# Earlier loads and two tile streams in the input stage; read-back, weight loads and transposes moved around the merge stages

### What does this kernel compute?

```python
def reference(x, c, w_ada, b_ada, g_pre, w_in, w_pool, ...):
    cond = jax.nn.silu(c)
    ...
    for l in range(DEPTH):
        mod = cond @ w_ada[l] + b_ada[l]
        shift, scale, gate = jnp.split(mod, 3, axis=-1)
        h = rmsnorm(x, g_pre[l]) * (1.0 + scale[:, None]) + shift[:, None]

        proj = h @ w_in[l]
        u_a, z_a, shifted, gate_a, gate_b = jnp.split(proj, split_in, axis=-1)

        pooled = causal_multiscale_pool(u_a)
        y_a = jnp.einsum('bsgc,gcd->bsgd', pooled, w_pool[l]).reshape(bsz, s, POOL_WIDTH)
        y_a = y_a * pool_scale[l] * jax.nn.silu(z_a)

        xs = token_shift(shifted, mu_shift[l])
        r, k, v, z_b, w_lo, a_lo = jnp.split(xs, split_shift, axis=-1)
        ...
        o = wkv7(rh, dh, kh, vh, -kk, kk * ah)
        ...
        y_b = (o + bonus.reshape(bsz, s, RWKV_WIDTH)) * jax.nn.silu(z_b)

        merged = (jax.nn.sigmoid(gate_a) * (y_a @ w_br_a[l])
                  + jax.nn.sigmoid(gate_b) * (y_b @ w_br_b[l]))
        out = merged @ w_out[l]

        x = x + gate[:, None] * rmsnorm(out, g_post[l])
    return x
```

### What does the change do?

The tiles of the input stage get their space at the start of the program, and the loads of the small inputs, of four chunks of w_ada and of eight token tiles (before: three buffers) are issued there, ahead of the constants; a barrier after the constants is gone. The norm and the transpose of a token tile become two streams, linked by marks, with two pairs of PSUM banks. The modulation moves into layer 0's main stage as a stream of its own, and the first projection waits for it by column block. hT and the merged tile are stored by blocks of 512 tokens. In the main stage the last two gate tiles of the D stream go to its end; the loads of merge weights are spread over its last 13 tiles; the read-back of the branch outputs becomes a stream of the main stage, each block after the last D group that reads that block of hT. In the merge stage the barrier between its two products is gone, layer 1 loads three quarters of w_out into free space in earlier column groups, the post-norm gain is made during the second column group, and in layer 0 the transposes of a token tile come two tiles late, instead of one. Left out of the diff: two blocks and some lines in which only the indexing of hT changes or the old place of a moved line is shown.

```diff
@@ -551,6 +551,34 @@
     BY = nc.alloc_psum_tensor("pBY", [128, 512], F32).ap()
     POOLB = [("pb%d" % i, pb[i]) for i in range(3)] + [("pbY", BY)]
 
+    NCH, NXT = 4, 8
+    A.reset(HSZ)
+    wch = [A.take([128, 4096], BF16) for _ in range(NCH)]
+    xt = [A.take([128, D], F32) for _ in range(NXT)]
+    xnb0 = [A.take([128, D], BF16) for _ in range(2)]
+    junk0 = A.take([128, D], BF16)
+    assert A.off <= TCAP - 7680 - 256
+
+    def ldc(kt):
+        s_ = kt % NCH
+        for hf in range(2):
+            k.dma("pool", wch[s_][:, hf * 2048:(hf + 1) * 2048],
+                  w_ada[0][kt * 128:(kt + 1) * 128, hf * 2048:(hf + 1) * 2048], "l_wch%d" % s_, w=["wch%d" % s_])
+
+    def ldx(tt_):
+        s_ = tt_ % NXT
+        k.dma("sp", xt[s_], x_in[tt_ * 128:(tt_ + 1) * 128, :], "l_xt%d" % s_, w=["xt%d" % s_])
+
+    k.dma("sp", cT, cT_in, "l_c", w=["cT"])
+    k.dma("sp", msk, msk_in, "l_msk", w=["msk"])
+    k.dma("sp", cnt2, cnt2_in, "l_cnt2", w=["cnt2"])
+    for l in range(2):
+        k.dma("sp", cols[l], cols_in[l], "l_cols%d" % l, w=["cols%d" % l])
+    for i in range(NCH):
+        ldc(i)
+    for i in range(NXT):
+        ldx(i)
+    A.reset(TCAP - 7680 - 256)
     mtmp = A.take([128, 128], F32)
     k.memset(identf, 0.0, ["identf"])
     k.asel(identf, identf, [[-1, 128]], ALU.not_equal, 1.0, 1, ["identf"], ["identf"])
@@ -575,14 +603,9 @@
         k.memset(t_[64:128, 1:2], v_, [kk])
     k.memset(smask, 1.0, ["smask"])
     k.memset(smask.rearrange("p (c j) -> p c j", j=64)[:, :, 0:1], 0.0, ["smask"])
-    k.memset(ssq, 0.0, ["ssq"])
+    k.memset(ssq, 0.0, ["ssq0", "ssq1"])
     k.memset(one16, 1.0, ["one16"])
     k.scan(cnt16, one16, one16, ["one16"], ["cnt16"])
-    k.dma("sp", cT, cT_in, "l_c", w=["cT"])
-    k.dma("sp", msk, msk_in, "l_msk", w=["msk"])
-    k.dma("sp", cnt2, cnt2_in, "l_cnt2", w=["cnt2"])
-    for l in range(2):
-        k.dma("sp", cols[l], cols_in[l], "l_cols%d" % l, w=["cols%d" % l])
     for g in range(4):
         for i, (c_, ck_) in enumerate(((cnt16, "cnt16"), (cnt2, "cnt2"))):
             k.ts1(invc[:, i * 4 + g, :], c_, float(2 ** (g + 1)), ALU.min, [ck_], ["invc"])
@@ -599,7 +622,6 @@
         k.ts1(dcs[l][:, DHKK:DHKK + 8], cols[l][:, CKK:CKK + 8], 0.5, ALU.mult, [ck], [dk])
         k.ts1(dcs[l][:, DNKK:DNKK + 8], cols[l][:, CKK:CKK + 8], -1.0, ALU.mult, [ck], [dk])
         k.ts1(dcs[l][:, DHPS:DHPS + 8], cols[l][:, CPSC:CPSC + 8], 0.5, ALU.mult, [ck], [dk])
-    P.barrier()
 
     def col(l, c):
         return cols[l][:, c:c + 1]
@@ -631,12 +653,12 @@
             for j in range(8):
                 ft = hf * 8 + j
                 k.tr(ptb[:, j, :], xnb[:, ft * 128:(ft + 1) * 128], ident, [xnk, "ident"], [pk])
-            k.cp(hT[:, hf * 8:hf * 8 + 8, tt_ * 128:(tt_ + 1) * 128], ptb[:, 0:8, :], [pk],
+            k.cp(hT[:, tt_ // 4, hf * 8:hf * 8 + 8, tt_ % 4 * 128:tt_ % 4 * 128 + 128], ptb[:, 0:8, :], [pk],
                  ["hT%d" % (tt_ // 4)], eng=("act" if hf else "dve"))
 
     def s1_mod(l, hT, tb):
         for ft in range(NKT):
-            v = hT[:, ft, tb * 512:(tb + 1) * 512]
+            v = hT[:, tb, ft, :]
             if ft % 3 == 2:
                 k.act(v, v, AF.Identity, ["hT%d" % tb, "gsc", "modc%d" % l], ["hTm%d_%d" % (tb, ft)],
                       bias=modc[l][:, ft:ft + 1], scale=gsc[:, ft:ft + 1])
@@ -658,23 +680,7 @@
         return out
 
     def phase0(hT, pre):
-        A.reset(HSZ)
-        NCH = 4
-        wch = [A.take([128, 4096], BF16) for _ in range(NCH)]
-        xt = [A.take([128, D], F32) for _ in range(3)]
-        xnb = [A.take([128, D], BF16) for _ in range(2)]
-        junk = A.take([128, D], BF16)
-        assert A.off <= TCAP - 7680
-
-        def ldc(kt):
-            s_ = kt % NCH
-            for hf in range(2):
-                k.dma("pool", wch[s_][:, hf * 2048:(hf + 1) * 2048],
-                      w_ada[0][kt * 128:(kt + 1) * 128, hf * 2048:(hf + 1) * 2048], "l_wch%d" % s_, w=["wch%d" % s_])
-
         def adamm():
-            for kt in range(NCH):
-                ldc(kt)
             for kt in range(NKT):
                 s_ = kt % NCH
                 for c in range(32):
@@ -686,15 +692,23 @@
             k.tt(modc[0][:, 0:32], BU[:, 0:32], cols[0][:, CB_ADA:CB_ADA + 32], ALU.add, ["pbU", "cols0"], ["modc0"])
             mk_gsc(0)
 
-        def xs_():
+        def xa():
             for tt_ in range(16):
-                s_ = tt_ % 3
-                k.dma("sp", xt[s_], x_in[tt_ * 128:(tt_ + 1) * 128, :], "l_xt%d" % s_, w=["xt%d" % s_])
-                s1_norm(tt_, xt[s_], "xt%d" % s_, junk, xnb[tt_ % 2], "xnb%d" % (tt_ % 2))
-                s1_tr(tt_, xnb[tt_ % 2], "xnb%d" % (tt_ % 2), hT, (("pbFA", FA), ("pbFB", FB)))
-        P.merge_streams(streams(adamm, xs_))
-        for tb in range(4):
-            s1_mod(0, hT, tb)
+                s_ = tt_ % NXT
+                if tt_ >= 2:
+                    P.ctl("need", "xb%d" % (tt_ - 2))
+                s1_norm(tt_, xt[s_], "xt%d" % s_, junk0, xnb0[tt_ % 2], "xnb%d" % (tt_ % 2))
+                if tt_ + NXT < 16:
+                    ldx(tt_ + NXT)
+                P.ctl("mark", "xa%d" % tt_)
+
+        def xb():
+            bks = ((("pbFA", FA), ("pbFB", FB)), (("pbFC", FC), ("pb0", pb[0])))
+            for tt_ in range(16):
+                P.ctl("need", "xa%d" % tt_)
+                s1_tr(tt_, xnb0[tt_ % 2], "xnb%d" % (tt_ % 2), hT, bks[tt_ % 2])
+                P.ctl("mark", "xb%d" % tt_)
+        P.merge_streams(streams(xb, xa, adamm))
         P.barrier(("l_pw", "l_dw", "l_lw", "l_wmvd"))
 
     def main_phase(l, hT, off):
@@ -849,10 +863,13 @@
                     k.dma("pool", wmvu[q * 32:(q + 1) * 32, :], w_mvu[0], "l_wmvu", w=["wmvu"])
             k.memset(cy[:, 0:1], 0.0, ["cy_k"])
             for tb in range(4):
+                if l == 0:
+                    P.ctl("need", "mod%d" % tb)
                 H = Hold()
                 P.ctl("alloc", H)
                 for kt in range(NKT):
-                    k.mm(H.v(W), dw[0][:, kt, :], hT[:, kt, tb * W:(tb + 1) * W], kt == 0, kt == NKT - 1, ["dw0", hk(tb)], [H])
+                    k.mm(H.v(W), dw[0][:, kt, :], hT[:, tb, kt, :], kt == 0, kt == NKT - 1,
+                         ["dw0", hk(tb)] + (["hTm%d_%d" % (tb, kt)] if l == 0 else []), [H])
                 shift_evict(H, f_r, "f_r", col(l, CMU_LO), dc(l, DOMU_LO), cy[:, 0:1], "cy_k", tb, tb % 2)
                 P.ctl("free", H)
                 k.act(tw[0:64, tb * W:(tb + 1) * W], f_r[0:64, :], AF.Tanh, ["f_r"], ["tw"])
...
@@ -1286,7 +1303,8 @@
                     P.ctl("free", H)
                     k.stt(f_y, f_y, col(l, CLB + p), bon, ALU.add, ALU.add, ["f_y", ck, "bon" + sk], ["f_y"])
                     k.stt(yo[yi], f_y, 0.5, z2, ALU.mult, ALU.mult, ["f_y", "z2" + sk], ["yo%d" % yi])
-                    k.dma("sp", yabT[HF + p * 128:HF + (p + 1) * 128, tb * W:(tb + 1) * W], yo[yi], "s_yo%d" % yi, r=["yo%d" % yi])
+                    k.dma("sp", yabT[HF + p * 128:HF + (p + 1) * 128, tb * W:(tb + 1) * W], yo[yi], "s_yo%d" % yi, r=["yo%d" % yi],
+                          w=["yb%d" % tb])
                 P.ctl("mark", "B%d" % si)
 
         ditems = []
@@ -1303,10 +1321,11 @@
                         k.tt(dst, BU[:, 96:112], cols[la][:, CB_ADA + q * 16:CB_ADA + (q + 1) * 16], ALU.add, ["pbU", "cols%d" % la], [mk_])
                     else:
                         k.tt(dst, BU[:, 96:112], dst, ALU.add, ["pbU", mk_], [mk_])
-        for c in range(32):
-            ditems.append(("g", c, 0))
+        gates = [("g", c, 0) for c in range(32)]
+        ditems += gates[:30]
         for g in range(4):
             ditems += [("u", g, 0), ("u", g, 1), ("z", g, 0), ("z", g, 1)]
+        ditems += gates[30:]
 
         def dload(i):
             kind, a_, b_ = ditems[i]
...
@@ -1412,10 +1431,11 @@
                     dt_ = 2 * a_ + b_
                     k.stt(st[q], H.v(W), dc(l, DHPS + dt_), sA[:, 0:W], ALU.mult, ALU.mult, [H, dk, "sA"], ["st%d" % q])
                     P.ctl("free", H)
-                    k.dma("sp", yabT[dt_ * 128:(dt_ + 1) * 128, tsl], st[q], "s_st%d" % q, r=["st%d" % q])
+                    k.dma("sp", yabT[dt_ * 128:(dt_ + 1) * 128, tsl], st[q], "s_st%d" % q, r=["st%d" % q], w=["ya%d" % tb])
                 P.ctl("mark", "De%d" % n)
 
-        def run(pf):
+        def run(pf_):
+            pf, ldy = pf_
             lists = streams(*(f for i_, f in enumerate((sB1,sF,sB2,sE1,sE2,sP2,sP1,sA_,sD2,sD1)) if ONLY is None or i_ in ONLY))
 
             def keys(ls):
@@ -1429,10 +1449,30 @@
 
             def sS():
                 P.ctl("need", "B%d" % (NSI - 1))
-                pf(sorted(scan_keys))
+                last = {}
+                for n, i, kind, a_, b_, tb, part in dgroups():
+                    last[i] = n
+                for j, ld in enumerate(pf(sorted(scan_keys))):
+                    P.ctl("need", "De%d" % last[len(ditems) - 13 + j])
+                    ld()
```

(120 more changed lines are left out.)

### What does the profiler show before the change?

The page is one execution under the profiler, slowest core; times in us unless marked ns, Lnnn a source line. Parts: engine busy times, 40 slices in busy tenths (PEclk is TensorE's granted clock), DMA queues, the critical chain, the costliest instruction groups (busy, mean ns, idle before and its releaser), DMA issues.

```text
span 4156.5 us, 106645 instructions; the slowest of 8 cores (4129.3 to 4156.5 us)
## 1 busy us (share of the span) xinstructions
PE 3577.8 (86%) x40596; PEld 1804.7 (43%) x40596; DVE 2431.9 (59%) x5985; ACT 1797.8 (43%) x3604; POOL 600.2 (14%) x837
## 2 busy tenths in 40 slices
PE   1149999999999998999698986999999999887888
PEld 1125554555555553444243443445454555443333
DVE  2257777677777750045365566477777777763444
ACT  1146665656666652311000333566666666551001
POOL 1111011011011012211001000222112221103010
PEclk9999999999999999999899998999999999887899
DMA  8743255354344349533356533444335443219475
GB/s 166 146 70 59 48 72 71 58 69 66 58 66 72 56 79 140 78 51 46 116 117 126 128 111 112 49 57 62 52 52 64 56 60 55 30 25 116 110 145 152
DMA packets 496120, 339.41 MB, mean 82 GB/s; under 512 B 357472, under 2 KB 466304, under 8 KB 487168
## 3 DMA queue, kind: packets, MB, share of 16 engines
q0 software_dynamic: 394512, 170.84, 35.2%
q1 hardware_dynamic: 101104, 161.74, 12.7%
HBM read 431.96 MB, written 71.32 MB: 121 GB/s over the span
## 4 chain that ended last, share of the span: by engine, by line
PE 70%; DVE 11%; DMA 7%; issue 6%; ACT 4%; POOL 1%; DVEq 1%; SPq 0%; ACTq 0%; POOLq 0%
PE pb L406 40%; PE pBY L406 11%; PE pF L406 10%; PE pFC L406 5%; ACT big L420 4%; DVE big L424 4%; DVE big L436 4%; DMA big<-w_ada 3%; PE pBU L406 2%; PE pFC L411 2%; DMA big<-w_out 1%; DVE big L428 1%; DMA big<-w_br_b 1%; DMA big<-w_pool 1%; DVEq L290 1%
## 5 line engine op out<-in xcount | busy, mean ns | idle before, releaser
L406 PE MATMUL pb<-big 128*128 128x512 bf16 (+3 forms) x10282 | 2093.4, 350 | 120.7 <-DMA big<-w_out 26.6
L406 PEld LDWEIGHTS pb<-big 128*128 128x128 bf16 (+2 forms) x10282 | 804.1, 101 | 1016.3 <-issue 298.7
L141 POOL DMA_DIRECT2D big<-w_in x648 | 484.1, 771 | 2102.9 <-PE pb L406 826.3
L420 ACT ACTIVATE big<-big 128x64 bf16<-128x64 f32 (+5 forms) x1000 | 464.2, 474 | 491.0 <-DVE big L436 229.5
L406 PE MATMUL pF<-big 64*64 64x128 bf16 (+2 forms) x15080 | 616.1, 218 | 38.9 <-ACT big L420 11.9
L420 ACT ACTIVATE big<-pb 128x512 f32<-128x512 f32 (+2 forms) x478 | 245.6, 518 | 896.2 <-PE pb L406 854.9
L406 PE MATMUL pBY<-big 128*128 128x512 bf16 (+4 forms) x2678 | 551.3, 340 | 53.8 <-DVE big L436 23.1
L406 PEld LDWEIGHTS pF<-big 64*64 64x64 bf16 (+1 forms) x15080 | 386.0, 108 | 369.4 <-issue 254.6
L424 DVE TENSOR_TENSOR big<-big 128x8 bf16<-128x8 f32 (+9 forms) x800 | 405.4, 509 | 198.6 <-ACT big L420 142.4
L420 ACT ACTIVATE big<-pFC 128x512 bf16<-128x512 f32 (+1 forms) x655 | 390.6, 596 | 302.5 <-PE pFC L406 237.2
L420 ACT ACTIVATE big<-pF 128x512 bf16<-128x512 f32 (+3 forms) x559 | 339.8, 608 | 365.6 <-PE pF L411 186.9
(11 more groups left out here) (123 smaller groups left out, 2191.4 us busy)
## 6 DMA issues: line engine op xcount, KB each, us to landing
big<-w_in POOLq DMA_DIRECT2D x648, 128.0 KB, 4.4
big<-w_ada POOLq DMA_DIRECT2D x96, 512.0 KB, 8.1
big<-x SPq DMA_DIRECT2D x32, 1024.0 KB, 8.5
sgT<-big SPq DMA_DIRECT2D x192, 128.0 KB, 2.9
big<-sgT SPq DMA_DIRECT2D x192, 128.0 KB, 3.5
big<-w_out POOLq DMA_DIRECT2D x32, 512.0 KB, 18.5
xmid<-big SPq DMA_DIRECT2D x16, 1024.0 KB, 5.9
yabT<-big SPq DMA_DIRECT2D x96, 128.0 KB, 1.9
```

What stands on the lines that cost most here:

```text
L141: return e.dma_start(out=out, in_=in_)
L406: self.P.op("pe", lambda e: e.matmul(rv(out), lhsT, rhs, start=start, stop=stop, skip_group_check=skip), r, w, cost=max(64.0, self._n(out) ...
L420: return e.activation(out=rv(out), in_=rv(in_), func=func, scale=scale, **kw)
```

### What were the times without the change?

| | us |
|---|---|
| time, median of 3 runs (lowest to highest) | 4187.63 (4156.39 to 4570.18) |
| the profiled execution's own time | 4158.02 |
| its span on the slowest core | 4156.5 |
| PE busy | 3577.8 (86%) |
| DVE busy | 2431.9 (59%) |
| ACT busy | 1797.8 (43%) |
| POOL busy | 600.2 (14%) |

### What did the forecast say?

The prediction took transfers to limit the input stage after the change. It summed 60, 55 and 20 us to 135, took off 10 for returning waits, and forecast 4040 us, range 3990 to 4110.

### Faster or slower?

The kernel now needs 4.3% less time.

The kernel after takes 4006.26 us (median of 4 runs, 3986.33 to 4099.74) against 4172.67 us (median of 4, 4156.39 to 4570.18). The ratio, over the runs in which no die showed a lowered clock (two of the four after, at 3986.33 and 3987.08 us, and three of the four before), is 0.9567 with a 95% interval of 0.9471 to 0.9663: faster by about 4.3%.

What follows compares the result with a forecast made beforehand.

Steps and rivals of the forecast that it cites:

- 60 in the input stage: Input stage: earlier loads, eight tiles in flight and norm beside transposes bring the first large matmul to about 210 us, 60 us gained.
- 55 of waits at the merges: Merges of both layers: TensorE's waits for the branch outputs read back and for w_out, with small waits, give 55 us.
- 20 from the later transposes: Output product of layer 0: transposing two tiles late gives back 7 us in 100 over 300 us, so 20 us.
- 10 for waits that return elsewhere: Whole kernel: 10 us taken off the summed gains of 135 us because some waits come back in other places.
- What limits it then is the transfers.: Input stage after the change: transfers, at about 200 GB/s while loading, set the limit.
- Its 36 MB at 200 GB/s: Input stage: about 36 MB written on chip (w_ada 16.8, x 16.8, first projection weights 2), at about 200 GB/s while loading.
- the wait for the normalised tile: Output product of layer 0: PE busy 88.15 us in 100, mostly for want of this tile; 7 us in 100 should return.
- The strongest way to the other side: Main stage: reordered merged streams give TensorE a worse queue order, losing more over 2,400 us than is gained; time 4200 us.

### Why was the prediction right, and where its steps were not?

The prediction was 4040 us with a range of 3990 to 4110, and faster by over 2%. The kernel took 4006.26 us by the median, 3987.08 us in the profiled execution, just below the range. The prediction summed 125 us: 60 in the input stage, 55 of waits at the merges, 20 from the later transposes, less 10 for waits that return elsewhere; taken off the 4158.02 us of the profile before, that is 4033, not 4040. The median span fell by about 167 us. The direction was right, but only the transposes had both the mechanism and roughly the size, and that the sum came so near is in part luck: about 36 us too much at the merges and transposes stood against 76.5 us that it missed in the main stages.

**The main cause: the tiles of the input stage are normalised and transposed in two streams.** With norm and transposes put back into one stream, all else as after, the first large matmul comes 54.2 us later (265.1 against 210.9 us, medians over the cores) and the median span grows by 58 us. That is the most that one edit gives back of the 167 us; the main stages, below, hold another 66.5, most of it from two edits that overlap. The prediction had the input stage's gain right (60 us forecast, 60.9 measured, first large matmul at about 210 us) by a wrong step: "What limits it then is the transfers." Its 36 MB at 200 GB/s are 180 us, and the 30 us from there to 210 had no term. The runs show the transfers as the limit only for the first part: up to 154 us the DMA engines are full (221 and 204 GB/s, some 33 MB), but the last eight tiles, up to the first large matmul at 211 us, run with the DMA share at 0.37. What sets the end is VectorE's own sequence for one tile. Before, one tile at a time, the chain goes round three engines (timeline of core 7 of the kernel before):

```profile
237.27 0.69 DVE L443 COPY big<-pF 128x1024 bf16<-128x1024 bf16 x1 [1.26 <-PE pF L411]
238.11 1.02 ACT L420 ACTIVATE big<-pF 128x1024 bf16<-128x1024 bf16 x1 [6.66 <-PE pF L411]
239.03 1.90 ACT L420 ACTIVATE big<-big 128x2048 bf16<-128x2048 f32 x1
...
241.13 0.15 DVE L432 TENSOR_SCALAR nv<-ssq 128x1 f32<-128x1 f32 x1 [3.17 <-ACT big L420]
...
244.29 1.29 DVE L428 TENSOR_SCALAR big<-big,nv 128x2048 bf16<-128x2048 f32 x1
...
245.73 1.87 PE L411 MATMUL pF<-ident,big 128*128 128x128 bf16 x16 [7.71 <-DVE big L428]
```

TensorE transposes, ScalarE evicts (1.02 us) and only then squares the next tile (1.90), VectorE does the root in small steps and scales (1.29), TensorE transposes again: 9.57 us a tile, with every engine waiting for the others. After, VectorE is the only one that does not wait long (core 5 of the kernel after):

```profile
160.40 0.15 DVE L432 TENSOR_SCALAR nv<-ssq 128x1 f32<-128x1 f32 x1
...
161.56 0.69 DVE L443 COPY big<-pF 128x1024 bf16<-128x1024 bf16 x1 [0.49 <-PE pF L411]
...
163.32 1.90 ACT L420 ACTIVATE big<-big 128x2048 bf16<-128x2048 f32 x1
164.54 1.29 DVE L428 TENSOR_SCALAR big<-big,nv 128x2048 bf16<-128x2048 f32 x1
...
165.93 0.15 DVE L432 TENSOR_SCALAR nv<-ssq 128x1 f32<-128x1 f32 x1
```

The square of the next tile now lies beside VectorE's root of this one, and the period is VectorE's list: 165.93 - 160.40 = 5.53 us. The earlier loads, which the prediction had start some 16 us sooner, moved the last tile by only 1.5 us where norm and transposes were one stream. The token tiles and w_ada share the same transfers: in that kernel the last product with w_ada came at 147.04 us, against 148.41 before, though its loads began 17 us earlier, while 13 loads of token tiles instead of 8 had been issued by 150 us (slowest core of both). Four tiles had been transposed by the time of that product in both, so the tiles that came earlier waited in their buffers. The Trainium skill's page "DMA: Bandwidth & Descriptors", section "Issuing engines are not separate DMA queues", says that transfers started from different engines run on the same 16 DMA engines and interleave. The trace agrees: with SyncE loading token tiles and GpSimd w_ada, the share of the 16 engines was 0.98 in the first 100 us after the change.

**Merge waits: 55 us forecast, about 25 us measured** (merge 0 13.2, the idle time ahead of merge 1 5.8, the last merge with its product 7.3, less 1.5 us more idle ahead of merge 0). The step that failed took each wait that TensorE showed there before (11.42 us for the read-back, 12.86 and 13.73 us for w_out) as gone, all but the 10 us taken off. Waits were replaced. The barrier between main stage and merge stayed, and with the read-back issued among the last stores it waits for the last gate store instead, 19.14 us in layer 0. With the read-back put back into the merge stage about 12 us were lost around the merges, not the 30 that the old waits for it add up to. At the start of layer 0's output product the wait for w_out gave way to 8.31 us for VectorE, which itself had waited 16.3 us in the 35 us around it for gate tiles from sgT. In layer 1 the wait for w_out, 11.4 us on core 5, went for good; that stage as a whole became 7.3 us shorter.

**The later transposes: 20 us forecast, 14.3 measured**, and not isolated by a run. The step that was mis-sized is the wait for the normalised tile: it fell as named, from 52.4 us to 14.6 and 4.1, but the waits for PSUM banks rose from 8.2 us to 31.6 (core 5). The busy share, from which the prediction took its 7 us in 100, stayed in the middle of the stage at 88 us in 100; what rose there was the number of matmuls in 100 us, from 436 (core 7) to 457 (core 5), with the granted clock at 0.97 instead of 0.93. TensorE's waits in this stage, core 5 before, then core 5 after (us in total, times, longest; pBU takes the transposes, pb and pF are banks of the product):

```profile
PE pBU L411 <- DVE big L428: 52.4, 16, 16.4
PE pb L406 <- DVE big L436: 5.5, 2, 2.9
```

```profile
PE pb L406 <- DVE big L436: 21.3, 7, 6.7
PE pBU L411 <- DVE big L443: 14.6, 1, 14.6
PE pF L406 <- DVE big L436: 10.3, 4, 6.5
```

VectorE is met again above all every fourth tile, when the modulation of a block goes ahead of the scaling that frees the banks (timeline after):

```profile
2274.42 3.64 DVE L432 TENSOR_SCALAR big<-big,gsc,modc 128x512 bf16<-128x512 bf16 x11 [1.28 <-ACT big L420]
...
2281.47 0.75 DVE L436 SCALAR_TENSOR_TENSOR big<-pb,big 128x512 f32<-128x512 f32 x1 [0.18 <-DVE big L436]
...
2282.36 3.93 PE L406 MATMUL pb<-big 128*128 128x512 bf16 x10 [6.52 <-DVE big L436]
```

**The main stages: no gain forecast, 66.5 us measured** (40.2 in layer 0, 26.3 in layer 1). This is the term that was missed. The spread of the loads was in the diff, and the kernel before showed its price: 21.5 us of waits for w_ada after layer 0's recurrence (core 5). Three runs say what it is worth. With the merge weights loaded in one burst again, all else as after, layer 0's main stage is 1.7 us longer, less than the runs differ by, and layer 1's 13.0 us. With the modulation also back in the input stage, which gives layer 0's recurrence its old order, the burst costs layer 0 23.5 us, the wait for w_ada is back at 21.8 us, and layer 0's main stage takes 1747.5 us (1743.9 before). With the modulation back alone, layer 0's main stage is 16.0 us longer than after and the input stage 9.5 us. These 16 us are no wait for w_ada, since that kernel has none; in the new order TensorE does 230 more matmuls within the recurrence, in time that it idled (44.7 us of idle time there instead of 57.9, core 5), and has about as many fewer left behind it. Why the scheduler places them so is not shown by these runs. The two cures overlap: either one alone takes away the wait for w_ada. Moving two gate tiles to the end gave nothing in layer 0 and 4.6 us in layer 1. Of layer 1's 26.3 us about 9 stay unassigned. The strongest way to the other side that the prediction named, a worse order of the merged streams, did not come: the order changed as it said, and for the better.

### What carries over to other kernels?

When a stage handles tiles one after another round several engines, the gain lies in letting the next tile's first engine start before this tile's last one ends; see whose list of operations then fills the period before calling the transfers the limit. A burst of prefetches costs only what it meets: look what other loads are due in the same stretch, and spread the burst or clear the others first. A wait taken off a barrier is gained only if nothing else that the barrier waits for stands behind the moved work on the same queue.

### What did the runs show of the hardware that was not expected?

A store of 128 KB to device memory that SyncE issued in 0.32 us and that landed in 1.7 us (median) took up to 3.37 us to issue and 9.8 us (median of four) to land when read-backs of 1 MB were issued between the stores. The read-backs are slow to issue by themselves: with all of them behind the last store, one took 0.38 to 3.71 us to issue. Operations of VectorE on one element per partition took 0.15 to 0.16 us each and started 0.26 us apart, so that the root of one tile, 12 such operations from 241.13 to 244.29 us in the timeline above, took as long as the square (1.90) and the scaling (1.29) of the tile's 2048 elements together. The page "VectorE: DVE Perf Modes" of the Trainium skill, section "The TRN2 errata — SBUF-src ops pay a fixed extra latency per instruction", says that many small operations pay the fixed cost each time; the trace agrees, with these 0.15 us for a single element.
